# Expert weights in transfers of four rows per partition: 4 MB pieces of the first matrix, 2 MB pieces of the second

## The diff under test

Transfers of w1 become 4 MB (four slots, four rows per partition), those of w2 2 MB (two slots, four rows per partition). Each has a semaphore of its own, and PE waits once for each. Four rows on one partition change which row of the weights a partition holds, so the gather reads its columns at a stride of 4, and the transpose of the hidden activations does too; the order of the two column blocks in the hidden banks is changed to suit. Ahead of the loop the first pieces are loaded in another order: chunk 8 after `uh3`, chunks 4 and 0 after `ua3`, then 10 and 12.

```diff
--- before.py
+++ after.py
@@ -43,6 +43,8 @@
 SLOT = 2048
 NSLOT = 16
 CHUNKS = 12
+W1_ROWS, W2_ROWS = 4, 4
+PIECES = {**{c: W1_ROWS for c in range(0, 8, W1_ROWS)}, **{c: W2_ROWS // 2 for c in range(8, 12, W2_ROWS // 2)}}
 GROUP = 4
 TURNS = NE // GROUP
 NLIST = 32
@@ -342,8 +344,8 @@
         pos_ready = sem("onehot_ready")
         list_ready = sem("list_ready")
         pads_ready = sem("pads_ready")
-        ld = [sem(f"slot_loaded{s}") for s in range(NSLOT)]
-        pair_ld = [sem(f"slot_pair_loaded{s}") for s in range(NSLOT // 2)]
+        ld = {(s, w): sem(f"slots{s}_to_{s + w - 1}_loaded") for s, w in
+              sorted({(n % NSLOT, PIECES[n % CHUNKS]) for n in range(GROUP * CHUNKS) if n % CHUNKS in PIECES})}
         chunk_used = sem("chunk_used")
         t_full, t_free = sem("turn_full"), sem("turn_free")
         h_full, h_used = sem("hidden_full"), sem("hidden_used")
@@ -386,25 +388,29 @@
         def chunk_src(e, part):
 
             if part < 8:
-                src = expert_w1[0, ds(e, 1), P * part:P * part + 2 * P, :]
-                return src.rearrange("o (p k) n -> p (o k) n", k=2)
+                src = expert_w1[0, ds(e, 1), P * part:P * (part + W1_ROWS), :]
+                return src.rearrange("o (p k) n -> p (o k) n", k=W1_ROWS)
             m = part - 8
-            src = expert_w2[0, ds(e, 1), 2 * P * m:2 * P * (m + 1), :]
-            return src.rearrange("o (p k) n -> p (o k) n", k=2)
+            src = expert_w2[0, ds(e, 1), 2 * P * m:2 * P * m + W2_ROWS * P, :]
+            return src.rearrange("o (p k) n -> p (o k) n", k=W2_ROWS)
 
         def slot_dst(slot, part):
-            width = 2 if part < 8 else 1
-            return ring[:, slot * SLOT:(slot + width) * SLOT].rearrange("p (k n) -> p k n", k=2)
-
-        def paired(n):
-
-            return n % CHUNKS < 8
+            rows = W1_ROWS if part < 8 else W2_ROWS
+            return ring[:, slot * SLOT:(slot + PIECES[part]) * SLOT].rearrange("p (k n) -> p k n", k=rows)
+
+        def begins(n):
+
+            return n % CHUNKS in PIECES
+
+        def piece_of(c):
+
+            first_ = max(m for m in PIECES if m <= c % CHUNKS) - c % CHUNKS + c
+            return first_ % NSLOT, PIECES[first_ % CHUNKS]
 
         def loads_of(c):
 
-            if paired(c):
-                return pair_ld[c % NSLOT // 2], 2, sum(paired(m) for m in range(c % NSLOT // 2 * 2, c + 1, NSLOT))
-            return ld[c % NSLOT], 1, 1
+            same = [m for m in range(GROUP * CHUNKS) if begins(m) and piece_of(m) == piece_of(c)]
+            return ld[piece_of(c)], len(same), sum(m <= c for m in same)
 
         def take_parts(eng, t):
 
@@ -519,8 +525,6 @@
             wait_filled(sp, "pv3")
             for n in range(17, 21):
                 load_unit(n)
-            wait_filled(sp, "ga0")
-            first(0)
             wait_filled(sp, "ga3")
             for n in range(21, 25):
                 load_unit(n)
@@ -530,12 +534,11 @@
             sp.wait_ge(spec_ready, 8)
             load_bias(b2raw, expert_b2, "b2")
             sp.dma_start(g2b, norm2_g.partition_broadcast(P)).then_inc(in_name["g2b"], 16)
-            first(6)
-            for c, g in ((8, "uh1"), (9, "uh3"), (4, "ua3"), (2, "ua3")):
+            for c, g in ((8, "uh3"), (4, "ua3"), (0, "ua3")):
                 wait_filled(sp, g)
                 first(c)
-            for c in (10, 11, 12, 14):
-                for s in (c, c + 1)[:2 if paired(c) else 1]:
+            for c in (10, 12):
+                for s in range(c, c + PIECES[c % CHUNKS]):
                     wait_unit_used(sp, max(n for n in range(len(UNITS)) if s in (UNIT_RAW[n], UNIT_HI[n % 2])))
                 first(c)
 
@@ -545,16 +548,16 @@
             with sp.Fori(0, TURNS - 1) as it:
                 for c in range(GROUP * CHUNKS):
                     n = c + NSLOT
-                    if paired(n) and n % 2:
+                    if not begins(n):
                         continue
-                    last = c + paired(n)
+                    last = c + PIECES[n % CHUNKS] - 1
                     wait_used(it * GROUP + last // CHUNKS, it * (GROUP * 10) + 10 * (last // CHUNKS), last % CHUNKS)
                     sp.dma_start(slot_dst(n % NSLOT, n % CHUNKS),
                                  chunk_src(it * GROUP + n // CHUNKS, n % CHUNKS)).then_inc(loads_of(n % 48)[0], 16)
             for n in range((TURNS - 1) * GROUP * CHUNKS + NSLOT, NCH):
-                if paired(n) and n % 2:
+                if not begins(n):
                     continue
-                e, part = divmod(n - NSLOT + paired(n), CHUNKS)
+                e, part = divmod(n - NSLOT + PIECES[n % CHUNKS] - 1, CHUNKS)
                 wait_used(e, 10 * e, part)
                 sp.dma_start(slot_dst(n % NSLOT, n % CHUNKS), chunk_src(n // CHUNKS, n % CHUNKS)).then_inc(loads_of(n % 48)[0], 16)
 
@@ -564,7 +567,7 @@
                 with sp.Fori(0, n_over) as i:
                     e = sp.value_load(olist[0:1, ds(i, 1)], min_val=0, max_val=NE - 1)
                     sp.wait_ge(y_full, i + NE)
-                    for c in (0, 2, 4, 6, 8, 9, 10, 11):
+                    for c in PIECES:
                         sp.dma_start(slot_dst(c, c), chunk_src(e, c)).then_inc(loads_of(c)[0], 16)
             for t in range(TT):
                 for w in range(2):
@@ -909,8 +912,8 @@
                     kk = 4 * half + k
                     for t in range(2):
                         for a in range(3):
-                            first_col = kk // 2 * 2 * P + kk % 2
-                            mm = pe.matmul(bank[:, k * P:(k + 1) * P], parts[:, a, t, first_col:first_col + 2 * P - 1:2],
+                            first_col = kk // W1_ROWS * W1_ROWS * P + kk % W1_ROWS
+                            mm = pe.matmul(bank[:, k * P:(k + 1) * P], parts[:, a, t, first_col:first_col + W1_ROWS * (P - 1) + 1:W1_ROWS],
                                            sel[:, t, :], start=(t == 0 and a == 0), stop=(t == 1 and a == 2))
                 mm.then_inc(t_full, 1)
 
@@ -920,18 +923,18 @@
                 pe.wait_ge(h_used, count)
                 for b in range(2):
                     for h in range(2):
-                        c = 2 * b + h
+                        c = 2 * h + b
                         pe.matmul(hid[h * 64:(h + 1) * 64, b, :], selB[:, pos, :], b1p[:, c * 512:(c + 1) * 512],
                                   start=True, stop=False, skip_group_check=True)
                 pe.wait_ge(t_free, gathered)
                 for k in range(8):
                     slot = (c0 + k) % NSLOT
-                    if k % 2 == 0:
-                        pe.wait_ge(pair_ld[slot // 2], nth[k])
+                    if begins(k):
+                        pe.wait_ge(loads_of(c0 + k)[0], nth[k])
                     w = ring[:, slot * SLOT:(slot + 1) * SLOT]
                     for b in range(2):
                         for h in range(2):
-                            c = 2 * b + h
+                            c = 2 * h + b
                             mm = pe.matmul(hid[h * 64:(h + 1) * 64, b, :], cols[:, k, :], w[:, c * 512:(c + 1) * 512],
                                            start=False, stop=(k == 7), skip_group_check=True)
                     if k < 7:
@@ -942,7 +945,7 @@
                 pe.wait_ge(hact_ready, count)
                 pe.wait_ge(t_free, use)
                 for i in range(4):
-                    mm = pe.transpose(tbk[:, i * P:(i + 1) * P], hact[:, i // 2, (i % 2)::2], ident)
+                    mm = pe.transpose(tbk[:, i * P:(i + 1) * P], hact.rearrange("p b n -> p (b n)")[:, i::4], ident)
                 mm.then_inc(t_full, 1)
 
             def second(pos, odd, c0, nth, count, turned):
@@ -955,12 +958,12 @@
                 pe.wait_ge(t_free, turned)
                 for m in range(4):
                     slot = (c0 + 8 + m) % NSLOT
-                    pe.wait_ge(ld[slot], nth[8 + m])
+                    if begins(8 + m):
+                        pe.wait_ge(loads_of(c0 + 8 + m)[0], nth[8 + m])
                     w = ring[:, slot * SLOT:(slot + 1) * SLOT].rearrange("p (k n) -> p k n", k=2)
                     for kk in range(2):
                         f = 2 * m + kk
-                        b, half, r = f // 4, (f // 2) % 2, f % 2
-                        lhs = hT[:, 2 * b + r, half * 64:(half + 1) * 64]
+                        lhs = hT[:, f % 4, f // 4 * 64:(f // 4 + 1) * 64]
                         for h in range(2):
                             wd = h ^ odd
                             mm = pe.matmul(ybk[h * 64:(h + 1) * 64, :], lhs, w[:, kk, wd * 512:(wd + 1) * 512],
```

## The computation

```python
x = x + merged @ w_out[layer]
hn = rmsnorm(x, norm2_g[layer])
x = x + moe(hn, ...)          # top-4 of 32 experts
# per expert e, on the tokens that chose it:
hb = clamped_swiglu(xb @ w1[e] + b1[e])   # w1[e]: 1024 x 2048, 8 MB
y  = hb @ w2[e] + b2[e]                   # w2[e]: 1024 x 1024, 4 MB
# clamped_swiglu: x_glu, x_lin = h[..., ::2], h[..., 1::2]; clips, then
#   x_glu * sigmoid(1.702 * x_glu) * (x_lin + 1)
out = segment_sum(y * gate)               # back to the tokens
```

## The kernel as it stood

| | us |
|---|---|
| median of three runs | 1192.6 |
| lowest, highest | 1191.37, 1195.57 |
| the profiled execution, own time | 1194.19 |
| its span in the profile | 1192.3 |
| PE busy | 1069.5 (90%) |
| PE matmuls of w1 (L935) | 450.0 |
| PE matmuls of w2 (L966) | 228.3 |
| share of the last chain: PE, DMA, DVE, ACT | 62%, 23%, 8%, 4% |

### Profiler output for the unedited kernel

How to read it: one execution, slowest core, us unless ns; L and a number is a source line. 1 busy time by engine, 2 the same in 40 slices (tenths; PEclk the granted TensorE clock), 3 DMA queues, 4 the chain that set the end, 5 groups by cost and what they waited for, 6 DMA issues and landing times.

```text
span 1192.3 us, 14568 instructions
## 1 busy us (share of the span) xinstructions
PE 1069.5 (90%) x5828; PEld 513.7 (43%) x5829; DVE 354.7 (30%) x667; ACT 185.9 (16%) x273; POOL 35.7 (3%) x28
## 2 busy tenths in 40 slices
PE   6899999969998999899999989988999899889897
PEld 5766989843333333333333333333333333333332
DVE  5998654661212121212112121212121212121212
ACT  4423543430001011000100010001000100010000
POOL 1700001010000000000000000000000000000000
PEclk9999999979999999999999999999999999999999
DMA  9422559639999999999999999999999999999995
GB/s 292 151 77 71 177 136 331 266 148 413 426 426 425 427 426 426 427 425 428 424 428 424 428 425 427 426 427 427 425 428 424 428 425 428 424 428 425 428 425 212
DMA packets 63060, 436.19 MB, mean 366 GB/s; under 512 B 6825, under 2 KB 25338, under 8 KB 30202
## 3 DMA queue, kind: packets, MB, share of 16 engines
q1 hardware_dynamic: 62088, 433.68, 88.6%
q10 hardware_dynamic: 946, 2.17, 0.6%
HBM read 434.19 MB, written 1.05 MB: 365 GB/s over the span
## 4 chain that ended last, share of the span: by engine, by line
PE 62%; DMA 23%; DVE 8%; ACT 4%; issue 2%; DVEq 0%; SPq 0%; ACTq 0%
PE ps L935 26%; DMA ring<-in_expert_w 22%; PE ps L966 14%; PE ps L913 3%; PE ps L988 3%; ACT shared L1242 3%; PE ps L624 2%; PE ps L626 2%; PE ps L625 2%; PE ps L945 2%; DVE slot_parts L428 1%; PE ps L924 1%; DMA ring<-in_w_in 1%; DVE shared L1628 1%; PE ps L822 1%
## 5 line engine op out<-in xcount | busy, mean ns | idle before, releaser
L935 PE MATMUL ps<-ring,shared 128*64 128x512 f32 x2048 | 450.0, 593 | 20.4 <-DMA ring<-in_expert_w 20.4
L935 PEld LDWEIGHTS ps<-ring,shared 128*64 128x64 f32 x2048 | 146.2, 137 | 305.9 <-issue 257.6
L966 PE MATMUL ps<-ring,shared 128*64 128x512 f32 x1024 | 228.3, 599 | 11.5 <-ACT shared L1242 11.5
L1628 DVE TENSOR_SCALAR shared<-ps 128x512 f32<-128x512 f32 x32 | 22.1, 692 | 429.7 <-PE ps L935 429.7
L1252 ACT ACTIVATE shared<-shared 128x512 f32<-128x512 f32 x32 | 20.2, 630 | 754.8 <-DVE shared L1628 754.8
L966 PEld LDWEIGHTS ps<-ring,shared 128*64 128x64 f32 x1024 | 71.6, 137 | 149.5 <-issue 134.2
L1641 DVE COPY shared<-ps 64x512 f32<-64x512 f32 x32 | 21.9, 683 | 315.9 <-PE ps L966 315.9
L988 PE MATMUL ps<-shared 128*128 128x512 f32 x128 | 59.2, 605 | 12.5 <-DVE shared L1642 12.5
L913 PE MATMUL ps<-sel,shared 128*128 128x128 bf16 x816 | 53.7, 225 | 17.5 <-ACT shared L1242 16.2
L428 DVE TENSOR_TENSOR slot_parts<-ring,slot_parts 128x2048 fp32r<-128x2048 f32 x24 | 55.9, 2331 | 38.7 <-ACT slot_parts L1076 38.7
L624 PE MATMUL ps<-u_parts,slot_parts 128*128 128x256 f32 x224 | 65.0, 290 | 2.3 <-DVE slot_parts L1323 1.3
(11 more groups left out here) (241 smaller groups left out, 793.1 us busy)
## 6 DMA issues: line engine op xcount, KB each, us to landing
ring<-in_expert_w SPq DMA_DIRECT2D x128, 2048.0 KB, 29.3
ring<-in_expert_w SPq DMA_DIRECT2D x128, 1024.0 KB, 32.0
ring<-in_w_in SPq DMA_DIRECT2D x17, 1024.0 KB, 5.9
ring<-in_w_out SPq DMA_DIRECT2D x4, 1024.0 KB, 9.1
ring<-in_w_hyena_up SPq DMA_DIRECT2D x2, 1024.0 KB, 7.5
ring<-in_w_attn_up SPq DMA_DIRECT2D x4, 512.0 KB, 13.0
xh<-in_x SPq DMA_DIRECT2D x2, 512.0 KB, 3.7
out<-xh SPq DMA_DIRECT2D x4, 256.0 KB, 2.5
```

Source lines behind the costliest of these rows:

```text
L935: mm = pe.matmul(hid[h * 64:(h + 1) * 64, b, :], cols[:, k, :], w[:, c * 512:(c + 1) * 512], start=False, stop=(k == 7), skip_group_check= ...
L966: mm = pe.matmul(ybk[h * 64:(h + 1) * 64, :], lhs, w[:, kk, wd * 512:(wd + 1) * 512], start=False, stop=(f == 7), skip_group_check=True)
L1628: v.tensor_scalar(glu, hid[:, :, 0::2], LIMIT, None, ALU.min).then_inc(glu_ready, 1)
```

## A guess before measuring

The prediction took the experts to be bound by bytes, with the DMA engines at share 1.0. It added 12 + 3.5 + 1 + 3.6 = 20 us to 1192.6, giving 1212.6, and predicted 1212 us, between 1199 and 1220.

## Timing with the edit

The kernel needs nearly the same time, 0.19% less.

| | before | after |
|---|---|---|
| median, 20 runs each | 1191.84 us | 1190.94 us |
| lowest, highest | 1190.96, 1195.72 | 1189.13, 1193.10 |
| ratio after/before | | 0.9981, 95% interval 0.9973 to 0.9990 |
| span of the profiled execution | 1192.3 us | 1190.1 us |

What follows compares the result with a forecast made beforehand.

Steps and rivals of the forecast that it cites:

- Bound by the stream of weights: In the experts, from about 268 us, bytes set the time: DMA share 1.0, some 425 GB/s until the last weights land.
- The rate should not change: In the experts' weight stream, longer pieces win nothing: 423 GB/s with w1 alone, 421 with w2 alone.
- The first expert matmul moves by 12 us: Ahead of the expert loop, the bias queues behind 14 MB of late weights; first expert matmul from 263.79 to about 276 us.
- PE comes back at the lower clock, +1: At the start of the experts, PE, idle for 12 us, may return at the lower clock: +1 us.
- The stream starts once four chunks are used, +3.5: At the expert loop's start, the stream starts again after four used chunks, not two: +3.5 us.
- Four chunks behind the last piece, +3.6: At the end, four chunks of matmuls follow the last piece of w1, not two: 7.3 us for 3.65, +3.6.
- The rival that was named, a higher rate: In the 910 us stream, longer runs lift the rate over 2%, 19 us or more, ending at 1188; chance of faster 0.04.
- The chance of slower, 0.91: For the whole kernel's time, the chance given to slower by over 0.3% was 0.91.

## Looking back

### Why the prediction of 1212 us was wrong

The main cause of the outcome: the stream of weights runs 1.1% faster, 431 GB/s for 426 between 300 and 1160 us, because the same bytes come in half as many runs (a run is what one partition gets in one piece), and each run costs a DMA engine a fixed time beside its bytes. With 4 MB and 2 MB transfers but the runs put back to their old 16 and 8 KB, the kernel kept 426 GB/s and took 1198.1 us, ratio 1.0037 for 0.9981. So the longer runs are worth 0.56%, 6.7 us, and the coarser pieces cost 0.37%, 4.4 us; what stays is 0.2%. In the two profiled executions the stream gains 9.5 us between the loop's first issue and the matmuls on the last piece of w1, and coarser pieces give back about 4 at the start and 3.4 at the end.

The forecast of 1212.6 us lies 21.7 us above the measured 1190.9. Two steps failed: the start, forecast 12 us later (and 1 more for the clock), moved by 0.6, and the rate, forecast unchanged, took 9.5 off.

- **Bound by the stream of weights: right.** DMA share 1.0 before and after, and the chain's last wait is for a piece of w1 (until 1167.06 us before, 1161.6 after). PE's own work is nearly as long: in the changed kernel's trace the wait for that piece held it by only 0.3 us.
- **"The rate should not change": wrong, 9.5 us.** It rested on two windows of 3 us, 423 GB/s on w1 with runs of 16 KB and 421 on w2 with 8 KB. Such a window holds 1.3 MB, about one piece, and its neighbours in the last 90 us scatter from 396 to 456; it can't show 1%. The packets of the trace can, and those of before were enough:

| run | median time of its packet | twice a run of half the size |
|---|---|---|
| 8 KB | 313 ns | |
| 16 KB | 613 ns | 626 ns |
| 32 KB (after) | 1215 ns | 1226 ns |

  A run costs 11 to 13 ns beside its bytes. On each of 16 engines the weights took 1024 x 613 + 1024 x 313 ns = 948 us before, and take 512 x 1215 + 512 x 613 ns = 936 us now: 1.3%, of which 1.1% show in the rate. With 4 MB and 2 MB transfers but short runs the rate stayed at 426 GB/s, so the size of the transfers gives nothing. With long runs in one matrix alone, either of them, it was 428 GB/s, and the kernel took 1194.1 us (w1, ratio 1.0012) and 1195.4 (w2, ratio 1.0022). The Trainium skill, DMA: Bandwidth & Descriptors, section "Measured (HBM→SBUF, 128 partitions, SWDGE, issued from GpSimd)", puts the shortest time of a 4 KB transfer down to about 10.5 ns a packet; the 11 to 13 ns here, on transfers that SP issued, are near it.
- **"The first expert matmul moves by 12 us": wrong, it moved by 0.6** (264.40 for 263.79). The forecast had chunks 4 and 0 wait for the matmul that ends at 238.7 us, as the last group of the mixers' up-projections. That matmul is the last of the product with w_out, as the DVE piece on `xh` behind it in the chain shows. The group that they wait for was filled some 20 us earlier. The kernel before shows it: its issues of chunks 4 and 2, which wait for that same group, stand at

```profile
216.91 0.80 SPq L471 DMA_DIRECT2D ring<-in_expert_w  x2
```

  In the changed kernel SP issued chunks 4 and 0 at 218.87 us, chunk 10 at 229.84 and chunk 12 just before the bias at 241.50. The window from 228 to 240 us moves 412 GB/s, the stream dries up by 256 us, and the last bias transfer has landed by 259.9; PE wants the bias at 262.9. That the bias queues behind the weights was right: it took a median of 12.0 us to land, 9.3 before, and with each piece split into two transfers of 64 partitions, which halves the rate, it took 45 us and more and PE waited 33.0 us for it. At the full rate it just costs nothing.
- **"PE comes back at the lower clock, +1": did not come about,** since PE waited no longer there than before: the first expert's 64 w1 matmuls took 13.75 us along the chain of waits, as before (13.9 from the first's start to the last's end). The size was right: after the wait of 33.0 us they began at a granted clock of 0.50, the lower of its two levels, and took 14.95 us for the usual 13.9.
- **"The stream starts once four chunks are used, +3.5": right.** The loop's first issue comes 7.1 us after the first expert matmul, for 3.65 before.
- **"Four chunks behind the last piece, +3.6": right as a count in this execution** (7.09 for 3.65), but it is not a cost that could be won back whole: PE's own work ended only 0.3 us earlier, or 1.8 with 1.5 us of matmuls slowed by a lower clock taken off. With the second piece of w1 of every fourth expert, the last one's among them, in two transfers of 2 MB, the ratio fell from 0.9981 to 0.9966, about 1.8 us, and the two intervals overlap. With the loop's first transfer in halves as well it was 0.9948, 1188.1 us, 3.9 us below the changed kernel and clear of its interval.
- **The rival that was named, a higher rate, was the true one,** but was put at "over 2%" to reach the other side. With the 12 us gone, 1.1% was enough. Its own sum was off too: 19 us below 1212.6 is 1193.6, and 1188 takes 24.6 us or 2.7%.
- **The chance of slower, 0.91, was too high** for a sum in which 12 of 20 us hung on one misread row.

### What to carry to other kernels

When a kernel is bound by a long stream of queued transfers, as here, price the runs, not the transfers: take the median packet time of two run lengths from the trace; twice the short one less the long one is the fixed cost, and it shows a per cent that windows of a few us hide. Then take off what coarser pieces cost at the edges: the stream starts once a whole piece is free, and a whole piece of work stands behind the last landing, as far as the engine's own work does not end as late. Here halving just the pieces at the edges got 3.9 us back and nearly kept the rate (430 GB/s for 431). And before a wait is dated from a chain, look at what its semaphore's instruction writes, or at when the waiting engine issued the next thing; a neighbouring row is not the same event.

### What the hardware showed beside that

Splitting each piece into two transfers of 64 partitions, with the same runs, took the kernel from 1191 to 2150.9 us: 210 GB/s at a DMA share of 1.00, and a 16 KB run took 1253 ns for 613. The Trainium skill, SBUF — State Buffer, section "Door 1: The DMA port swizzle (why `[64,N]` ≈ `[32,N]`)", has it that 64 partitions reach 8 of 16 ports, some 218 GB/s; by that rule, the trace agrees.

The other seven executions profiled start their first expert's w1 matmuls anywhere from 260.1 to 264.4 us, and the granted clock goes with most of that. Count from the issue of the first load for the mixers' up-projections:

| kernel | that issue, us | first expert w1 matmul | between | granted clock, 240 to 248 us |
|---|---|---|---|---|
| before | 163.14 | 263.79 | 100.7 | 0.60 |
| long runs in w2 alone | 163.29 | 263.97 | 100.7 | 0.61 |
| changed | 165.09 | 264.40 | 99.3 | 0.79 |
| long runs in w1 alone | 161.91 | 260.60 | 98.7 | 0.79 |
| last piece in halves | 162.20 | 260.11 | 97.9 | 0.93 |
| large transfers, short runs | 162.66 | 260.63 | 98.0 | 0.97 |
| both edges in halves | 163.02 | 260.93 | 97.9 | 0.99 |

The changed kernel's execution is 3.2 us behind that with long runs in w1 alone already at the issue, and its granted clock averaged 0.89 between 90 and 120 us, for 1.00 there. The two go together in seven traces; no experiment changed the clock by itself. The spread is more than the change moved: a single profile says how long the stream is, not which kernel is faster.
